# Differential-attention score steps grouped in pairs, in a two-layer hybrid transformer step

### What does this kernel compute?

```python
q_d = rope(rmsnorm(q_d.reshape(B, L, N_DIFF_HEADS, 2, DIFF_HD), p['q_norm_g']), pos, DIFF_ROT, ROPE_THETA)
k_d = rope(rmsnorm(k_d.reshape(B, L, N_DIFF_HEADS, 2, DIFF_HD), p['k_norm_g']), pos, DIFF_ROT, ROPE_THETA)
...
def diff_attn_block(q, qpos, k, v, kpos, lam):
    s = jnp.einsum('bqhcd,bkhcd->bhcqk', q, k).astype(jnp.float32) * (DIFF_HD ** -0.5)
    visible = (kpos // CHUNK)[None, :] <= (qpos // CHUNK)[:, None]
    s = jnp.where(visible, s, -jnp.inf)
    p = jax.nn.softmax(s, axis=-1)
    a = p[:, :, 0] - lam * p[:, :, 1]
    return jnp.einsum('bhqk,bkhe->bqhe', a.astype(v.dtype), v)
```

### What was edited?

On PE, prompt steps 2 and 3, 5 and 6, 7 and 8 have their score matmuls directly behind one another, where the later of the two stood or near it; the sample steps' scores (4 and 9) come behind the fill of their step instead of ahead of it. The shares of fill are dealt anew, with one chunk left for the end where three were. DVE takes the maxima in the new order, and the sum of the queries' sample rows moves right behind `combine(3)`. ACT prepares the next weights (`hi("D", 4, ...)`) in two halves, after `turn(3)` and `turn(4)`.

```diff
--- before.py
+++ after.py
@@ -873,19 +873,35 @@
                                 ins = e.matmul(ps[rows, BANK["o"]:BANK["o"] + HW], aTs[:, c, :], v, start=(c < 2), stop=(c >= NT - 1))
                         ins.then_inc(*S.up("o_ready", (hh, ib)))
 
+                    def step(n, chunks):
+                        fill(chunks)
+                        weighted(n)
+                        if n:
+                            values(n - 1)
+
                     fill(2 * FILL_MID)
                     scores(0)
                     scores(1)
-                    for n in range(10):
-                        if n == 0:
-                            fill(FILL_SHARE[n])
-                        if n + 2 < 10:
-                            scores(n + 2)
-                        if n:
-                            fill(FILL_SHARE[n])
-                        weighted(n)
-                        if n:
-                            values(n - 1)
+                    step(0, FILL_SHARE[0])
+                    scores(2)
+                    scores(3)
+                    step(1, FILL_SHARE[1])
+                    fill(FILL_SHARE[2])
+                    scores(4)
+                    step(2, 0)
+                    step(3, FILL_SHARE[3])
+                    scores(5)
+                    scores(6)
+                    step(4, FILL_SHARE[4])
+                    step(5, FILL_SHARE[5])
+                    scores(7)
+                    scores(8)
+                    step(6, FILL_SHARE[6])
+                    fill(FILL_SHARE[7])
+                    scores(9)
+                    step(7, 0)
+                    step(8, FILL_SHARE[8])
+                    step(9, FILL_SHARE[9])
                     fill(len(FILL) - filled[0])
                     values(9)
                 for _ in S.bodies("R"):
@@ -1098,7 +1114,8 @@
                 + [("q", t, c) for t in range(NT) for c in range(KC)])
         FILL_FIRST = 18
         FILL_MID = 2
-        FILL_SHARE = (5, 4, 2, 6, 4, 5, 5, 4, 4, 1)
+        FILL_SHARE = (7, 3, 3, 3, 6, 3, 6, 3, 4, 4)
+        MAXES_BEHIND = {1: (2, 3), 2: (4,), 4: (5, 6), 6: (7, 8), 7: (9,)}
         FILL_DONE = {}
         for end in range(1, len(FILL) + 1):
             kind, t, c = FILL[end - 1]
@@ -1266,9 +1283,6 @@
                                 e.wait_ge(*S.own())
                                 e.activation(mer[:, ds(p * 2 + tt // 2, 1), (tt % 2) * HALF:(tt % 2 + 1) * HALF].rearrange("p a b -> p (a b)"),
                                              pv(bank, P, HALF), ACT.Copy).then_inc(*S.up(f"act_free_{bank}", ("ga", tt)))
-                                if tt == 3:
-                                    hi("D", 4, 0)
-                                    hi("D", 4, 1)
                             elif kind == "q":
                                 bank = f"mm{tt % 2}"
                                 e.wait_ge(*S.at("mm_ready", ("N", 3, tt)))
@@ -1343,6 +1357,8 @@
                     for n in range(10):
                         take_filled(n)
                         turn(n)
+                        if n in (3, 4):
+                            hi("D", 4, n - 3)
                         if n:
                             out(n - 1)
                         if n + 2 < 10:
@@ -1894,14 +1910,14 @@
                     maxes(1)
                     for n in range(10):
                         combine(n)
+                        if n == 3:
+                            e.wait_ge(*S.at("s_ready", ("q", 1)))
+                            sample_sum(rawq[0:DEC, NT, :], "mm1", ("N", 3, 4), "q'")
                         if n == NT + 2:
                             e.wait_ge(*S.at("act_free_o", ("o", NT)))
                             sum_of_sample(2 * p, "dve_free_o", "osum")
-                        if n + 2 < 10:
-                            maxes(n + 2)
-                        if ("s", 0) in filled_at(n - 1):
-                            e.wait_ge(*S.at("s_ready", ("q", 1)))
-                            sample_sum(rawq[0:DEC, NT, :], "mm1", ("N", 3, 4), "q'")
+                        for k in MAXES_BEHIND.get(n, ()):
+                            maxes(k)
                 for _ in S.bodies("R"):
                     e.wait_ge(*S.at("act_free_o", k=0))
                     sum_of_sample(2 * 4 - 1, "osum_done", "osum")
```

### What does the profiler show before the change?

The page is one execution under the profiler, slowest core; times in us unless marked ns, Lnnn a source line. Parts: engine busy times, 40 slices in busy tenths (PEclk is TensorE's granted clock), DMA queues, the critical chain, the costliest instruction groups (busy, mean ns, idle before and its releaser), DMA issues.

```text
span 2167.1 us, 43436 instructions
## 1 busy us (share of the span) xinstructions
PE 2151.3 (99%) x17696; PEld 2079.2 (96%) x17696; DVE 1219.6 (56%) x2107; ACT 975.5 (45%) x1882; POOL 871.5 (40%) x386
## 2 busy tenths in 40 slices
PE   7999999999999999999999999999999999999999
PEld 7889989999999999999998899899999999999999
DVE  6676666656355663266267676755563566523551
ACT  5655554445323442344246555544542335423441
POOL 4244433225343433433463354322353444334433
PEclk9999999999999999999999999999999999999999
DMA  5323222222222222221323233222222222223223
GB/s 176 99 85 100 83 83 91 72 92 82 78 82 95 79 86 82 98 98 61 107 89 103 68 112 100 71 72 80 88 78 98 78 81 96 80 88 98 88 70 110
DMA packets 76405, 193.71 MB, mean 89 GB/s; under 512 B 7760, under 2 KB 28848, under 8 KB 76208
## 3 DMA queue, kind: packets, MB, share of 16 engines
q1 hardware_dynamic: 67712, 184.51, 25.9%
q10 hardware_dynamic: 8496, 6.44, 0.9%
HBM read 177.50 MB, written 13.42 MB: 88 GB/s over the span
## 4 chain that ended last, share of the span: by engine, by line
PE 97%; DVE 2%; ACT 1%; DMA 0%; issue 0%; DVEq 0%; ACTq 0%
PE ps L653 13%; PE ps L651 13%; PE ps L652 13%; PE ps L700 7%; PE ps L701 7%; PE ps L702 7%; PE ps L1068 4%; PE ps L1067 4%; PE ps L1069 4%; PE ps L679 2%; PE ps L830 2%; PE ps L865 2%; PE ps L723 2%; PE ps L798 2%; PE ps L790 2%; PE ps L791 1%
## 5 line engine op out<-in xcount | busy, mean ns | idle before, releaser
L516 POOL TENSOR_TENSOR wlo<-raw,whi 128x1024 fp32r<-128x1024 f32 (+1 forms) x328 | 770.3, 2369 | 1015.3 <-ACT whi L1131 1015.3
L651 PE MATMUL ps<-hl,whi 128*128 128x272 f32 x2432 | 703.4, 289 | 0.0
L653 PE MATMUL ps<-hl,wlo 128*128 128x272 f32 x2432 | 701.5, 288 | 0.0
L652 PE MATMUL ps<-hl,whi 128*128 128x272 f32 x2432 | 700.1, 288 | 0.0
L651 PEld LDWEIGHTS ps<-hl,whi 128*128 128x128 f32 x2432 | 459.1, 189 | 0.0
L653 PEld LDWEIGHTS ps<-hl,wlo 128*128 128x128 f32 x2432 | 457.9, 188 | 0.0
L652 PEld LDWEIGHTS ps<-hl,whi 128*128 128x128 f32 x2432 | 457.6, 188 | 0.0
L1131 ACT ACTIVATE whi<-raw 128x1024 fp32r<-128x1024 f32 (+1 forms) x330 | 313.4, 997 | 204.6 <-PE ps L1069 179.4
L700 PE MATMUL ps<-whi,hl 128*128 128x256 f32 x1216 | 347.8, 286 | 0.0
L701 PE MATMUL ps<-wlo,hl 128*128 128x256 f32 x1216 | 343.2, 282 | 0.0
L702 PE MATMUL ps<-whi,hl 128*128 128x256 f32 x1216 | 342.8, 282 | 0.0
(11 more groups left out here) (239 smaller groups left out, 3329.3 us busy)
## 6 DMA issues: line engine op xcount, KB each, us to landing
raw<-in_w_units_dram SPq DMA_DIRECT2D x260, 512.0 KB, 4.7
raw<-in_w_down_units_dram SPq DMA_DIRECT2D x64, 352.0 KB, 3.4
kcT<-in_cache_k_dram SPq DMA_DIRECT2D x16, 256.0 KB, 2.8
out_new_k_prompt_dram<-rawk SPq DMA_DIRECT2D x8, 512.0 KB, 3.0
out_new_v_prompt_dram<-vd SPq DMA_DIRECT2D x8, 512.0 KB, 3.0
raw<-in_w_first_dram SPq DMA_DIRECT2D x6, 512.0 KB, 4.6
vc_n<-in_cache_v_dram SPq DMA_DIRECT2D x8, 256.0 KB, 5.2
vc_n<-in_cache_v_dram ACTq DMA_DIRECT2D x8, 256.0 KB, 2.6
```

Source lines behind the costliest of these rows:

```text
L516: e.tensor_tensor(wlo[:, s, a:b], raw[:, s, a:b], whi[:, s, a:b].bitcast(F32), ALU.subtract).then_inc(*S.up("w_ready", ("lo", j, part)))
L651: e.matmul(out, wh, hi, start=(c == 0), stop=False)
L652: e.matmul(out, wh, lo, start=False, stop=False)
L653: ins = e.matmul(out, wl, hi, start=False, stop=(c == KC - 1))
```

### What were the times without the change?

| quantity | value |
|---|---|
| median of 3 runs | 2168.65 us (2168.18 to 2168.94) |
| the profiled execution's own time | 2168.88 us |
| its span | 2167.1 us |
| PE busy | 2151.3 us (99%), 17696 matmuls |
| DVE, ACT, POOL busy | 1219.6 us (56%), 975.5 us (45%), 871.5 us (40%) |
| chain that ended last | PE 97%, DVE 2%, ACT 1%, DMA 0% |
| waits of PE for other engines | 12.2 us once (L743), 0.9 us in two waits (L723) |
| granted TensorE clock | 1.0 |
| successive fill matmuls of 128x256 (L798 to L800) | start about 0.12 us apart |

### What was expected?

PE was taken to bound the kernel where the change acts. Eight bodies saving 8.5 us, less 1.5 us of waits, gave 7 us saved and a forecast of 2161.6 us, range 2157 to 2168.

### Faster or slower?

The edit hardly moved the run time (+0.13%).

The changed kernel takes 2171.15 us (median of 20 runs, 2170.70 to 2172.31) against 2168.40 us (20 runs) of the kernel before: a ratio of 1.0013, with a 95% interval of 1.0007 to 1.0019. It is slower by 2.75 us, where 2161.6 us was forecast. The profiled execution has a span of 2169.0 us, at a granted clock of 1.0.

The account below looks back on a forecast made before the run.

Parts of the forecast that it names:

- PE bounds the kernel: Phase D's softmax pipeline: PE is busy 99% of the span, waits in no step; only its matmuls' spacing can shrink.
- A pair saves 0.38 us: Joined score matmuls on PE: 0.22 us from joining plus 0.16 us from the way in; three pairs about 1.1 us a body.
- 0.3 us for the first: Pair of steps 2 and 3, whose members had one transpose between them: saving put at 0.3 us.
- Waits take back 0.2 us a body: Tighter pipeline around steps 2 and 3: PE's waits cost 0.2 us a body, 1.5 us in all.
- The place looked at was step 2: Maxima of steps 2 and 3 follow each other on DVE: slack half a microsecond at step 2, none at step 3.
- Weight preparation and sample sum cost nothing: Moving the weight preparation and the sample sum touches engines with idle time and should cost nothing.
- The strongest way to the other side: Waits at steps 2, 3 and 8 of 1.6 us a body, 13 us in all, outweigh 8.5 us; slower: 0.08.

### Why was the prediction wrong?

The change was forecast to save 7 us and cost 2.75 us. The main cause is that the new order makes TensorE wait for the softmax chain on VectorE and ScalarE, 1.53 us in each of eight attention bodies, more than the 1.17 us that the order saves. It brings TensorE sooner to the transposes of the softmax results, and VectorE later to the results. With the row maxima taken over 128 keys only, which leaves out part of the computation and touches VectorE alone, a body lost 0.97 us less and the changed kernel took 2163.54 us instead of 2171.15, while the kernel before stayed where it was (2168.52 against 2168.33 us).

- *PE bounds the kernel, it is busy 99%, and only the spacing of its matmuls can shrink.* True of the kernel before, and no forecast of the changed one: a stretch without waits does not say how far away the next one is.
- *A pair saves 0.38 us, 0.3 us for the first, 1.1 us a body, 8.5 us in all.* Right. Six matmuls joined to six others add 0.35 us where they took 0.56 us alone, and values ahead of fill take 0.36 us instead of 0.53. The first pair saved 0.34 us: from the last fill matmul ahead of its scores to the first behind them, 2.10 us before and 1.76 us after. A body without its new waits would take 70.67 - 1.53 = 69.14 us, 1.17 us under the 70.31 of before.
- *Waits take back 0.2 us a body, 1.5 us in all.* This is the step that failed. They take 1.53 us a body, 12.2 us in all: about 0.4 us ahead of the transposes of step 3, 0.5 us at step 7, 0.4 us at step 8 and 0.18 us ahead of the last values. The 0.2 us, and the slack that it came from, had no reading of VectorE's or ScalarE's timeline behind them but the 1.22 us of one reduction.
- *The place looked at was step 2, where two maxima meet, with half a microsecond of slack, and step 3 with none.* Step 2 has no wait: its combination ends 1.15 us before TensorE comes. Before the change VectorE was ahead of TensorE by 2.16 us at step 3. Its combination ends 1.05 us later now, since the sample's scores went behind the fill and VectorE sat 1.36 us idle for them; and TensorE comes 1.45 us sooner, since the scores of step 5 and a chunk of fill no longer stand ahead of these transposes.
- *Step 7 was not seen at all.* There the combination of step 6, the sum of the sample's output, two maxima (0.96 and 1.23 us) and the combination of step 7 follow one another on VectorE from 224.94 to 231.49 us. Before, the maxima of step 7 were done ahead of the combination of step 6, since its scores came one step earlier. VectorE's slack there was 1.59 us; its combination ends 0.93 us later now, and TensorE comes 1.06 us sooner.
- *One chunk at the end instead of three* was not counted either. The values of step 9 now wait for ScalarE to free the bank they are written to. With three chunks put back a body was 0.17 us shorter than 70.67, and the kernel took 2170.67 us.
- *Weight preparation and sample sum cost nothing.* Wrong for the preparation. Half of it, 1.04 us on ScalarE, now stands ahead of the exponentials of step 6, and GpSimd's (POOL's) work behind it holds up VectorE. Moved to a stretch where ScalarE was idle, it gave a kernel of 2169.82 us: the wait at step 8 went and the one at step 7 grew, since GpSimd's work then fell on the combination of step 7. The sample sum was not tried alone.
- *The strongest way to the other side: waits of 1.6 us a body, at steps 2, 3 and 8, about 2173 us.* This is what happened, in size, and at two of its three steps; it had a chance of 0.08.

The order is not slow in itself: with the same order and only the fill dealt otherwise the kernel took 2167.30 us. And slack was scarce before the change: a single pair (steps 5 and 6) put into the kernel before paid its 0.38 us and lost 0.55 us at the transposes of step 3, which came early to a bank that ScalarE was still to copy; that kernel took 2169.94 us.

Of the mechanism behind the saving, the Trainium skill says in "TensorEngine Tiling (Array Packing)", section "Key Properties", that a change of tiling mode drains TensorE. The trace agrees: a lone group of six 64-row matmuls takes 0.56 us, the second six of a joined group 0.34 us in the kernel before. That the drain makes the difference, no run shows by itself.

What stays open: how the loss at step 7 divides between the two maxima one behind the other, the sum of the sample's output, VectorE's hold behind GpSimd (0.41 us) and ScalarE's later exponentials. With the preparation moved, the combination of step 6 came 0.42 us earlier, and without the hold of 0.41 us. Each is about what VectorE was late at step 7 (0.40 us), so by an estimate from that run either alone would have ended nearly all of the wait there. No run took them away one by one, or put the preparation back where it was.

### What carries over to other kernels?

An engine at 99% with no waits may come to a meeting point only tenths of a microsecond behind its partner (0.3 us behind ScalarE's copy, in the kernel before). Before work is moved out of a pipeline, take for each later meeting point when the partner's result was ready and when the engine came for it; the difference is the slack, and every piece moved away from ahead of that point is paid out of it, also a piece that gets shorter. Fill dealt anew moves these points too. To learn whether an order is bad or only starved, shorten the partner's work and run both orders: here that gave 7.6 us in one and nothing in the other.

### What did the runs show of the hardware?

A small VectorE operation with two operands in SBUF (on-chip memory) did not go on while GpSimd's tensor operation ran, and ended together with it. An operation on 128x1 that takes 0.22 us elsewhere takes 0.63 us in this place after the change, in each of the eight bodies. In the one shown it runs from 225.14 until 225.77, and GpSimd's (POOL's) operation ends at 225.76:

```profile
223.38 2.38 POOL L516 TENSOR_TENSOR wlo<-raw,whi 128x1024 fp32r<-128x1024 f32 x1 [1.73 <-ACT whi L1148]
```

With the weight preparation moved later it took 1.21 us, again up to POOL's end. In the kernel before, the same hold is there with slack around it, a 64x1 product of 1.18 us (0.15 us elsewhere) from 219.33 to 220.51, with POOL's work ending at 220.48; VectorE's operations of 32x256 with one operand in PSUM (where matmuls write) ran on beside POOL at 0.5 us each. The Trainium skill says in "GPSIMD Engine Reference", section "1. Specifications", that GpSimd's SBUF interfaces are shared with VectorE, with contention for VectorE instructions with two SBUF inputs. The trace agrees: the three holds above (0.63, 1.21 and 1.18 us) last up to the end of the GpSimd operation, within 0.03 us, however short VectorE's own is.

A wait cost more than its idle time in the trace. Ahead of the transposes of step 3 the profile shows 0.24 us idle, counted from the modelled end of the last matmul, and the starts of the matmuls show 0.40 us lost.
